# Block with gated mixers and a sparse mixture of experts: loads and helper matmuls of the expert and final stages put in another order

### What does this kernel compute?

```python
def hier_moe(h, w_rg, b_rg, w_re, b_re, w_e_gate, w_e_up, w_e_down):
    ...                                   # softmax over 4 groups, one group chosen, top 2 of its 8 experts
    combine = jax.nn.one_hot(gsel[..., 0], N_GROUPS, dtype=f32)[..., :, None] * exp_w[..., None, :]
    out = jnp.zeros_like(h)
    for gi in range(N_GROUPS):
        a = jnp.einsum('btd,edf->btef', h, w_e_gate[gi])
        u = jnp.einsum('btd,edf->btef', h, w_e_up[gi])
        act = jax.nn.silu(a) * u * combine[..., gi, :, None]
        out = out + jnp.einsum('btef,efd->btd', act, w_e_down[gi])
    return out
...
    x = x + g2 * hier_moe(h, ...)         # g2: one row for the prompt, one per new sequence
...
    y_prompt = rmsnorm(xp, final_norm)
    y_sample = rmsnorm(xs, final_norm)
```

### What was edited?

It touches the expert stage and the final stage, and the sums and weights stay the same.

- The prompt's gate row is no longer spread over 128 partitions by TensorE and copied by ScalarE, but loaded spread. The final norm row, which was loaded spread, is loaded as one row and spread by TensorE after step 8.
- The selection matrix of the last step's rows is made for three tiles before step 0 and for two behind the gate and up matmuls of step 0. The two choices are added on VectorE, and TensorE makes one transpose per tile, where it had two matmuls. ScalarE copies it after the first SiLU.
- Step 0's transposed tokens are copied in two halves, and its matmuls start after the first.
- The gate and up weights of the last two steps are loaded in halves (before: only those of the last), the last step's down weights after its gate and up weights, and then the residual rows of three tiles.
- The last step's rows are gated in two halves of 512 columns, each behind its half of the down matmuls.
- In the final stage all sums of kept rows come first, in an order by halves. The 64 new tokens' pairs lie on 128 partitions and are summed with one weight matrix of 128 x 64.

```diff
...
         sp.wait_ge(x2d, 2 * NT)
-        sp.dma_start(m.gp[0:1, :], m.mod_dram[0:1, 5 * D:]).then_inc(m.gate_row_loaded, 16)
+        sp.dma_start(m.gp[:, :], m.mod_dram[0, 5 * D:].partition_broadcast(128)).then_inc(m.gate_row_loaded, 16)
         sp.wait_ge(lmm, END)
...
                     load_gate_up(sp, m, ins, g, experts(g))
-                if s != ONCE and max(lo, WD_BUFS) <= d < hi:
+                if s == ONCE + 1:
+                    sp.wait_ge(dmm, ONCE + 1)
+                    sp.dma_start(m.fn[0:1, :], ins["final_norm"].rearrange("(a d) -> a d", a=1)).then_inc(norm_row, 16)
+                if s != ONCE and max(lo, WD_BUFS) <= d < hi and d != LAST:
                     sp.wait_ge(dmm, s + 1)
                     load_down(sp, m, ins, d, experts(d))
+                if g == LAST and lo == 0:
+                    sp.wait_ge(dmm, LAST - WD_BUFS + 1)
+                    load_down(sp, m, ins, LAST, experts(LAST))
+                    for t in range(SUMMED):
+                        sp.dma_start(m.x_again[t][:, :], m.x2_dram[tile_cols(t), :]).then_inc(m.x_again_loaded, 16)
             sp.wait_ge(gmm, hi if lo else hi - 2)
...
         a.activation(m.w[:, :, 1], m.w[:, :, 1], ACT.Exp).then_inc(ax, 1)
-        act.wait_ge(gate_spread, 1)
-        a.copy(m.gp[:, :].rearrange("p (a d) -> p a d", a=2), psum[:, 4:6, :]).then_inc(gate_kept, 1)
-        act.wait_ge(lmd, 1)
-        a.copy(m.rows_of[:, 0:SEQ], psum[:, 4, :])
-        a.copy(m.rows_of[:, SEQ:TOK], psum[:, 5, 0:TOK - SEQ]).then_inc(lkd, 1)
 
...
                 a.activation(sg[:, s % 2, :], psum[:, s % 2, 0:DE], ACT.Silu).then_inc(sgd, 1)
+                if s == 0:
+                    act.wait_ge(lmd, 1)
+                    a.copy(m.rows_of[:, 0:SEQ], psum[:, 4, :])
+                    a.copy(m.rows_of[:, SEQ:TOK], psum[:, 5, 0:TOK - SEQ]).then_inc(lkd, 1)
+                if s == LONE_AT:
+                    act.wait_ge(norm_spread, 1)
+                    a.copy(m.fn[:, :].rearrange("p (a d) -> p a d", a=2), psum[:, 2:4, :])
+                    a.copy(m.new_weight[:, :], psum[:, 7, 256:320]).then_inc(m.norm_kept, 1)
         all_steps(act, run)
...
                 pe.wait_ge(xev, s)
+            if s == LONE_AT + 2:
+                pe.wait_ge(m.norm_kept, 1)
             for c in range(KC):
                 last = te.transpose(psum[:, 2 + c // 4, 128 * (c % 4):128 * (c % 4) + 128], xg[:, s % 2, c::KC], m.ident[:, :])
+                if s == 0 and c == 3:
+                    last.then_inc(xtr_half, 1)
             last.then_inc(xtr, 1)
 
         def gate_up(s):
-            pe.wait_ge(*((m.gu_first_half, 64) if s == LAST else (m.gu_loaded[s % GU_BUFS], gu_count(s))))
-            pe.wait_ge(xev, s + 1)
+            halves = LAST - 1 <= s <= LAST
+            pe.wait_ge(*((m.gu_first_half[LAST - s], 64) if halves else (m.gu_loaded[s % GU_BUFS], gu_count(s))))
+            pe.wait_ge(*((xev, s + 1) if s else (xev_half, 1)))
             if s >= 2:
                 pe.wait_ge(acd, s - 1)
             for c in range(KC):
-                if s == LAST and c == KC // 2:
+                if s == 0 and c == 4:
+                    pe.wait_ge(xev, 1)
+                if halves and c == KC // 2:
                     pe.wait_ge(m.gu_loaded[s % GU_BUFS], gu_count(s))
...
             for hf in range(2):
+                if s == LAST and hf:
+                    last.then_inc(down_half, 1)
                 for c in range(2):
                     for u in range(1 if s == LONE_AT else 2):
                         last = te.matmul(psum[side(u), 4 + hf, :], aT[:, s % 2, c, side(u)], down_rows(s, u, c)[:, 512 * hf:512 * hf + 512],
                                          start=c == 0, stop=c == 1)
             last.then_inc(dmm, 1)
 
-        def rows_of_last():
-            pe.wait_ge(lwd, 1)
-            for t in range(NT):
-                n = ROWS[t]
-                for k in range(2):
-                    last = te.matmul(psum[:, 4 + t // 4, 128 * (t % 4):128 * (t % 4) + n], slot_rows[0:n, NT * k + POS[t], :], m.ident[0:n, 0:n],
-                                     start=k == 0, stop=k == 1)
-            last.then_inc(lmd, 1)
+        def rows_of_last(lo, hi):
+            for p in range(lo, hi):
+                t, n = ORDER[p], PROWS[p]
+                pe.wait_ge(lwd, p + 1)
+                last = te.transpose(psum[:, 4 + t // 4, 128 * (t % 4):128 * (t % 4) + n], slot_rows[0:n, p, :], m.ident[0:n, 0:n])
+            if hi == NT:
+                last.then_inc(lmd, 1)
+
+        def spread_norm():
+            pe.wait_ge(norm_row, 16)
+            pe.wait_ge(xev, LONE_AT + 2)
+            for hf in range(2):
+                last = te.matmul(psum[:, 2 + hf, :], m.one_row[0:1, :], m.fn[0:1, 512 * hf:512 * hf + 512], start=True, stop=True)
+            pe.wait_ge(m.diag_done, 1)
+            te.transpose(psum[:, 7, 256:320], m.new_pairs[:, :], m.ident[0:64, 0:64]).then_inc(norm_spread, 1)
 
...
 
-        def spread_gate():
-            pe.wait_ge(m.gate_row_loaded, 16)
-            for hf in range(2):
-                last = te.matmul(psum[:, 4 + hf, :], r.ones[0:1, :], m.gp[0:1, 512 * hf:512 * hf + 512], start=True, stop=True)
-            last.then_inc(gate_spread, 1)
-
         def run(lo, hi):
             if lo == 0:
-                spread_gate()
+                pe.wait_ge(h2ev, NT + 1)
+                rows_of_last(0, EARLY_POS)
             x_transposes(lo)
-            if lo == 0:
-                pe.wait_ge(gate_kept, 1)
-                rows_of_last()
             for s in range(lo, hi):
                 gate_up(s)
+                if s == 0:
+                    rows_of_last(EARLY_POS, NT)
                 if s == 1:
                     over_tables()
                 if s + 1 < hi:
                     x_transposes(s + 1)
                 act_transposes(s)
                 down(s)
+                if s == LONE_AT:
+                    spread_norm()
         all_steps(pe, run)
...
             tt(wl[:, :, :], r.onehot_step[:, :, :, block_pair(LAST)], m.w[:, :, :].rearrange("p t k -> p k t"), ALU.mult)
-            for i in range(2 * NT):
-                k, p = divmod(i, NT)
-                last = v.tensor_scalar(slot_rows[:, i, :], m.slots[:, :], value[:, i:i + 1], wl[:, k, p:p + 1], ALU.is_equal, ALU.mult)
-            last.then_inc(lwd, 1)
+            last_slots(0, EARLY_POS)
+
+        def last_slots(lo, hi):
+
+            def add(p):
+                dve.wait_ge(lwk, p + 1)
+                v.tensor_tensor(slot_rows[:, p, :], slot_rows[:, p, :], slot_rows[:, NT + p, :], ALU.add).then_inc(lwd, 1)
+            for p in range(lo, hi):
+                for k in range(2):
+                    i = NT * k + p
+                    last = v.tensor_scalar(slot_rows[:, i, :], m.slots[:, :], value[:, i:i + 1], wl[:, k, p:p + 1], ALU.is_equal, ALU.mult)
+                last.then_inc(lwk, 1)
+                if p > lo:
+                    add(p - 1)
+            add(hi - 1)
 
...
         def pair_diagonals():
-            for t in range(SUMMED, NT):
-                for k in range(2):
-                    last = v.tensor_scalar(m.diag[:, t - SUMMED, k, :], m.ident[:, :], m.w[:, POS[t], k:k + 1], None, ALU.mult)
+            for k in range(2):
+                for t in range(SUMMED, NT - 1):
+                    v.tensor_scalar(m.diag[:, t - SUMMED, k, :], m.ident[:, :], m.w[:, POS[t], k:k + 1], None, ALU.mult)
+                last = v.tensor_scalar(m.new_pairs[:, k::2], m.ident[0:64, 0:64], m.w[0:64, POS[4], k:k + 1], None, ALU.mult)
             last.then_inc(m.diag_done, 1)
 
+        def gate_last_rows(c):
+
+            for hf in range(2):
+                cols = slice(512 * hf, 512 * hf + 512)
+                dve.wait_ge(*((dmm, LAST + 1) if hf else (down_half, 1)))
+                v.scalar_tensor_tensor(m.y_last[:, cols], psum[:, 4 + hf, :], prompt[:, c:c + 1], m.gp[:, cols], ALU.mult, ALU.mult).then_inc(last_gated, 1)
+                dve.wait_ge(last_gated, hf + 1)
+                i = v.scalar_tensor_tensor(m.y_last[:, cols], psum[:, 4 + hf, :], other[:, c:c + 1], m.y_last[:, cols], ALU.mult, ALU.add)
+                i.then_inc(yev if hf else m.y_half, 1)
+
         def gate_rows(s):
-            dve.wait_ge(dmm, s + 1)
+            if s != LAST:
+                dve.wait_ge(dmm, s + 1)
             if s >= 2 and s != LAST:
                 dve.wait_ge(sct[s % 2], 16 * (s // 2 if s % 2 else even(s - 2)))
             c = block_pair(s)
             dve.wait_ge(masked, 2 if c < NE // 2 else 4)
-            rows = (m.y_last[:, :] if s == LAST else yo[:, s % 2, :]).rearrange("p (a d) -> p a d", a=2)
+            if s == LAST:
+                gate_last_rows(c)
+                return
+            rows = yo[:, s % 2, :].rearrange("p (a d) -> p a d", a=2)
             gate = m.gp[:, :].rearrange("p (a d) -> p a d", a=2)
```

(94 more changed lines are left out.)

### Where does the old version spend its time?

One profiled execution on the slowest core, in us unless ns is written; L12 is line 12 of the kernel. 1 busy time (PEld: TensorE's weight loads), 2 busy tenths in 40 slices (PEclk: granted clock), 3 DMA queues, 4 the chain that ended last, 5 costly groups with the idle time before them and its releaser, 6 DMA issues. The chain is left out here.

```text
span 1148.2 us, 15183 instructions
## 1 busy us (share of the span) xinstructions
PE 1066.7 (93%) x5897; PEld 702.2 (61%) x5897; DVE 606.6 (53%) x1191; ACT 237.0 (21%) x662; POOL 154.4 (13%) x305
## 2 busy tenths in 40 slices
PE   5999998999999999998999999999996999997786
PEld 3355777777777877788767777774554333332222
DVE  3123737467797668266857455454456533332327
ACT  3110010377731222266210101000111000000002
POOL 3000500011413100033110000010001111211001
PEclk9899998999999999899999999999996999998998
DMA  9986643053434325223466523247967999999976
GB/s 334 346 261 185 216 79 77 9 140 78 74 74 74 77 45 119 29 76 93 154 215 169 95 74 74 74 152 314 362 248 276 405 420 416 419 418 418 415 295 222
DMA packets 98600, 230.19 MB, mean 200 GB/s; under 512 B 21461, under 2 KB 40206, under 8 KB 86596
## 3 DMA queue, kind: packets, MB, share of 16 engines
q1 hardware_dynamic: 88744, 206.37, 54.5%
q10 hardware_dynamic: 4804, 13.27, 3.5%
q0 software_dynamic: 4976, 9.52, 2.3%
HBM read 210.08 MB, written 27.27 MB: 207 GB/s over the span
## 5 line engine op out<-in xcount | busy, mean ns | idle before, releaser
L2828 PE MATMUL ps<-w_gate_up,xT 128*64 128x512 f32 x528 | 126.8, 618 | 11.9 <-DMA w_gate_up<-w_e_up 11.9
L696 PE MATMUL ps<-hT,w_ring 128*128 128x288 f32 x384 | 97.3, 414 | 3.7 <-PEq L105 3.7
L2828 PEld LDWEIGHTS ps<-w_gate_up,xT 128*64 128x64 f32 x528 | 40.4, 143 | 94.7 <-issue 78.7
L696 PEld LDWEIGHTS ps<-hT,w_ring 128*128 128x128 f32 x384 | 73.7, 194 | 23.9 <-issue 4.0
L2850 PE MATMUL ps<-w_down,actT 128*64 128x512 f32 x248 | 60.1, 613 | 8.3 <-DVE actT L3027 8.3
L1346 PE MATMUL ps<-hT,w_ring 128*128 128x288 f32 x264 | 67.7, 406 | 0.0
L1631 DVE SCALAR_TENSOR_TENSOR conv_y<-z_staged,convT,conv_y 128x600 f32<-128x600 f32 x72 | 59.7, 842 | 9.1 <-ACT conv_y L1081 7.3
L1346 PEld LDWEIGHTS ps<-hT,w_ring 128*128 128x128 f32 x264 | 49.3, 190 | 13.2 <-issue 0.5
L3023 DVE TENSOR_TENSOR act<-silu_gate,ps 128x256 f32<-128x256 f32 x17 | 7.2, 421 | 92.9 <-ACT silu_gate L2806 92.9
L2806 ACT ACTIVATE silu_gate<-ps 128x256 f32<-128x256 f32 x17 | 6.5, 384 | 221.3 <-PE ps L2828 221.3
L2990 DVE SCALAR_TENSOR_TENSOR y_block<-ps,slot_of_prompt,g_prompt 128x1024 f32<-128x1024 f32 x16 | 20.5, 1284 | 43.6 <-PE ps L2850 43.6
(11 more groups left out here) (588 smaller groups left out, 2025.4 us busy)
## 6 DMA issues: line engine op xcount, KB each, us to landing
w_ring<-w_in SPq DMA_DIRECT2D x15, 2048.0 KB, 13.9
w_down<-w_e_down SPq DMA_DIRECT2D x30, 1024.0 KB, 19.3
w_gate_up<-w_e_gate SPq DMA_DIRECT2D x28, 1024.0 KB
w_gate_up<-w_e_up SPq DMA_DIRECT2D x28, 1024.0 KB
w_ada_slots<-w_ada SPq DMA_DIRECT2D x8, 2048.0 KB, 8.9
w_gate_up<-w_e_gate SPq DMA_DIRECT2D x10, 512.0 KB, 23.1
w_gate_up<-w_e_up SPq DMA_DIRECT2D x10, 512.0 KB, 24.6
pair_scratch<-zero_rows SPq DMA_DIRECT2D x1, 4608.0 KB, 17.5
```

Of the source, the lines that this page charges most:

```text
L696: last = nc.tensor.matmul(psum[:, bank + hf, 0:HALF], w[:, c, 128 * q:128 * q + 128], x[:, c, HALF * hf:HALF * hf + HALF], start=c == 0, s ...
L2828: last = te.matmul(psum[side(u), s % 2, :], xT[:, c, side(u)], gu[s % GU_BUFS][:, u, :, c, :], start=c == 0, stop=c == KC - 1)
```

### What were the times without the change?

| | before |
|---|---|
| time, median of 3 runs | 1148.34 us (1147.98 to 1152.19) |
| profiled execution, its own time | 1149.93 us |
| its span | 1148.2 us |
| TensorE, VectorE, ScalarE, GpSimd busy | 93%, 53%, 21%, 13% |
| mean granted clock of TensorE | 0.964 |
| moved by transfers, mean | 230.19 MB, 200 GB/s |
| transfers from 900 to 1000 us of the span | 419 GB/s, share 1.02 |
| transfers from 1060 to 1080 us | 419 GB/s, share 1.01 |
| the expert matmuls with gate and up (L2828) | 126.8 us busy; waits for their weights 11.9 us in four waits |

### Did it help?

New time over old: 0.9938, so faster.

Over 18 runs of each kernel the changed one took 1145.99 us in the median (1143.08 to 1148.49) and the one before 1152.18 us (1146.71 to 1158.14); the medians lie 6.2 us apart. The ratio of the two kernels is 0.9938, 95% interval 0.9924 to 0.9952, or 7.1 us (5.5 to 8.8) of the 1152.18. It is not the quotient of the two medians (0.9946), which lies inside the same interval. The profiled execution took 1146.43 us, its span is 1144.7 us. The two profiles lie 3.5 us apart (1148.2 and 1144.7), less than the medians do.

What follows compares the result with a forecast made beforehand. Transfers at 419 GB/s set the pace from the second expert step until shortly before the end. Savings of 2.5 + 4 + 1.3 + 1 = 8.8 us, less 0.5, gave 1140.0 us, range 1136.5 to 1145.

Steps and rivals of the forecast that it cites:

- The base: Starting time of the kernel before: 1148.34 us from three runs, off which the forecast took 8.3 us.
- First step, 2.5 us: First expert step: gate and up matmuls ahead of the kept rows' matmuls free the buffer earlier; whole stream keeps 2.5 us.
- the low clock: First expert step: granted clock 0.50 from 878 to 882, so part of that step may run slower.
- The step before the last, 4 us: Step before the last: its first half of matmuls runs while the second half lands, saving about 4 of 8.48 us.
- the last step's weights follow directly: Last expert step: its weights come directly after those of the step before, and its down weights are early enough.
- Gating in halves, 1.3 us: Last gating: in two halves, one pass over 512 columns each stays behind the matmuls, saving 1.3 of 2.6 us.
- Final stage, 1 us saved: Final stage: VectorE busy nearly throughout until 1134; kept sums first, fewer matmuls and no norm load save about 1 us.
- The kept rows' sums ahead of the pairs: Final stage: kept rows' sums first, one of three items that together take only about 1 us off.
- the larger spread of the gate row and new waits: Deduction from the summed gain: 0.5 us less for the gate row's larger spread and new waits.
- The way to slower: TensorE at low clock: first step 14 us, halves land together, final matmuls 5 us more: 1157 us; chance of slower 0.06.

### Why was the forecast nearly right in size and missed its range?

The forecast was 1140.0 us, range 1136.5 to 1145, and the kernel took 1145.99 us, faster as forecast but 1 us outside the range. Two of its steps failed: the base that it subtracted from, and the final stage, where it counted 1 us saved and 2.2 us were given back. Either one alone would have left the time inside the range (1152.18 - 8.3 = 1143.9 us, or 1148.34 - 6.2 = 1142.1 us). "Kept rows" below are the rows of the last expert step, which stay in SBUF; a "scatter" is GpSimd's write of a step's rows to HBM, from where the final stage loads them again as "pairs". Times of profiles are counted from the end of the routing.

**What made the kernel faster.** Above all, the last expert steps end earlier, because TensorE no longer waits for a whole 4 MB of gate and up weights in the step before the last. It starts on the first half, and the down weights of the last step no longer stand ahead of that step's gate and up weights. After the arrival of the last weights of the step before the last, 3.65 us of its matmuls were left instead of 8.48. The second part is the first step, whose gate and up matmuls were brought ahead of matmuls for the kept rows, so that the next loads were issued earlier. The kept rows were complete at 241.1 us instead of 249.1. With the first step put back they were 2.75 us later and the end 2.8 us later (ratio to the kernel before 0.9953 instead of 0.9938). With the step before the last loaded whole, 3.9 us later and the end 2.4 us later (0.9971). With the old order of the last loads, 4.6 us later and the end 3.3 us later (0.9958). The intervals of these ratios overlap, so the measured times do not tell the parts apart. Single profiles do, with a spread of about 1 us: with the same code up to that point, the kept rows were complete at 240.0 and at 241.1 us in two profiles. The halves put alone into the kernel before gave nothing (1.0014, interval 0.9996 to 1.0032), as TensorE then waited for the last step's weights. So halves and load order are one gain, not two.

**The base, the first step that failed.** The forecast took 8.3 us off the 1148.34 us of three runs, a ratio of 1140.0 / 1148.34 = 0.9927, which lies inside the measured interval of 0.9924 to 0.9952. But 18 runs of the kernel before had a median of 1152.18 us, 3.8 us more. Three runs that themselves spread by 4.2 us (1147.98 to 1152.19) did not fix the base, and the range of the forecast left no room for it. Much of the spread arises ahead of what the change touches: in eight profiles, of this kernel, the one before and six variants, the routing ended between 867.3 and 873.3 us. Of the change only the load of the gate row and one small memset stand ahead of that point, and both ends of this range are profiles that have them.

**First step, 2.5 us.** The forecast had the stream earlier by that: up to 4 us from the order of the matmuls, less something for the low clock. The next load was issued 2.7 us earlier, and the weights of the step before the last arrived 2.1 us earlier. In four other profiles with the new first step the load was issued 3.6 to 4.1 us earlier than in the kernel before. The low clock, which the forecast named, cost 9.09 - 7.02 = 2.07 us in the changed kernel's profile, and 0.6 to 1.1 us in those four. Right in its mechanism, and in size within the spread.

**The step before the last, 4 us.** The time from the arrival of the last weights to the end of the matmuls fell from 8.48 to 3.65 us, by 4.8. Right, a little small. The forecast said that the last step's weights follow directly; that depends on the load order, as the changed kernel with the old load order and the kernel before with the halves alone both show, and the forecast gave the order no price.

**Gating in halves, 1.3 us.** From the end of the gate and up matmuls of the step before the last to the complete kept rows it was 20.75 us and is 19.69, so 1.1 us. Right by the trace; no run took this part out alone. These three steps sum to 7.8 us in the forecast and to 8.0 us in the traces.

**Final stage, 1 us saved, the second step that failed.** The forecast took VectorE as busy nearly throughout this stage and let fewer and earlier matmuls shorten it; it had no term for the arrival of the pairs. It was 23.6 us from the complete kept rows to the end of the last row pass before, and 25.8 after: 2.2 us were given back instead of 1 saved. VectorE stood idle for 3.28 us after the kept rows, waiting for the pairs of the first tile, and for 1.14 us more for those of the second. Before, these were ready when the kept rows were, and VectorE waited 0.96 and 1.18 us for TensorE instead. So 4.4 us of waits came and 2.1 us went.

The pairs were late because the kept rows had moved by 8.0 us and the landing of the last scatter only by 3.8, though the scatter was issued 6.9 us earlier: it had been issued into a stream that was still running. GpSimd waited 3.84 us for the landing in the kernel before, with a mean share of the transfer engines of 0.31 over this wait, and 6.90 us in the changed one, with 0.59. In the kernel before with the halves alone, which has the old loads, the scatter was issued 4.1 us earlier than in the kernel before and landed 0.7 us earlier (wait 7.15 us, share 0.52). With the residual rows of three tiles (1.5 MB) taken out of the stream ahead of it, the scatter landed 3.0 us earlier than in the changed kernel and the first pair sum started 3.2 us earlier, 1.2 us behind the kept rows. But its scatter was also issued 1.1 us earlier; against a profile that issued it at the same time, with the rows in the stream, the landing came 1.7 us and the first pair sum 3.3 us earlier. Its wait was 5.01 us at a share of 0.26, longer than the 3.84 us at 0.31 of the kernel before. So the running stream is not all of the wait, and what the rest is no run shows. The Trainium skill, "DMA: Bandwidth & Descriptors", section "Queues, rings and completion order", says that a DMA engine takes turns between the queues that have work, a packet at a time. By that rule a scatter is slowed by a stream that is still running, and the waits above agree with it except for that rest.

The kept rows' sums ahead of the pairs, which the forecast counted on, were worth nothing: with TensorE's old order in the final stage the kernel was not slower (0.9923, interval 0.9891 to 0.9955), and the final stage took 25.8 us as well. Where the kept rows came later than in the changed kernel, the pairs were there, but VectorE waited for TensorE: 1.88 us with the step before the last loaded whole and 2.64 us with the old load order. These final stages took 24.2 and 24.5 us, which is why less reached the end than the kept rows lost.

**Not priced apart.** The norm row spread by TensorE with the transposed weight matrix (1.91 and 0.20 us, at 996.74 of the span, where later steps wait for weights anyway) and the new tokens' pairs on 128 partitions were taken out in no run, and the gate row loaded spread only together with the rest of the first step. The forecast made its gain 0.5 us smaller for the larger spread of the gate row and new waits; no run shows that term by itself.

The way to slower that the forecast named did not come about: the first step took 9.09 us and not 14, the two halves landed apart (TensorE waited 0.90 us between them), and the first matmuls on the kept rows took 5.39 us where the kernel before had 7.04.

Together: 8.0 us earlier at the kept rows, less 2.2 in the final stage, 5.8 us at the end. The medians are 6.2 us apart, and the interval of the ratio is 5.5 to 8.8 us of 1152.18.

### What carries over to other kernels?

When a chain behind a bandwidth-bound stream is pulled forward, check at once what the stream still has to deliver: halving one load paid only with the next loads reordered, and the gain was cut where a scatter and the loads behind it could not move along. Then look for the wait that is last now: in two of the profiles with the new first step (TensorE's old order in the final stage, residual rows late) the step before the last waited for no weights at all, and the last wait, of 3.50 and 3.54 us, was in the step ahead of it, whose weights are still loaded whole. Forecast a ratio, and take the range of the time from the spread of the base, which three runs do not show. To compare two single profiles, count from a common event just ahead of the change.

### What did the runs show of the hardware?

- The granted clock of a part that was not changed differs between executions. In the 100 us from 500 on, the changed kernel's profile and one variant's (the residual rows taken out of the stream):

```profile
500.00:600.00 100.00, 93.35 (x911) 75.30 (x911) 66.32 (x183) 42.33 (x127) 27.26 (x90) 0.97 0.42 128
```

```profile
500.00:600.00 100.00, 94.07 (x927) 75.62 (x926) 68.13 (x188) 42.05 (x126) 27.18 (x90) 1.00 0.44 138
```

  The third column from the right is the granted clock, 0.97 and 1.00. The three profiles with 1.00 there had the earliest ends of the routing, 867.3 to 868.8 us; the five with 0.97 had 870.9 to 873.3. The difference lies in two stretches of 20 us, from 540 and from 580: the granted clock was 0.91 in each in the changed kernel and 1.00 in the variant, at the same busy time of TensorE to within 0.7 us. Why the clock fell in some executions and not in others, no run shows, nor that it alone moves the end of the routing. The 0.50 from 878 to 882 in the first step is half of full speed. The Trainium skill, "TensorE: Matmul & The Clock Gate", Part 1 (the HAM clock gate), gives TensorE two levels, 1.2 GHz when it has been idle and 2.4 GHz when busy. The first step agrees with it: TensorE was busy for 1.22 of the 4 us before it.
- The first 12 matmuls on the kept rows took 5.39 us, at a granted clock of 1.00, in the three profiles in which TensorE had been idle for 0.9 to 1.7 us. In the five in which it had been idle for 3.5 to 4.7 us they took 6.80 to 8.07 us (kernel before: 3.66 idle, 7.04 us, mean clock 0.76; halves alone: 4.72 idle, 8.07 us, mean clock 0.66).
- In the run with whole weights for the step before the last, TensorE began these matmuls 3.53 us after its last one, though the first half of the kept rows was complete at 1110.79 and the matmuls began at 1114.38. The profile shows no releaser ("issue"). It was 4.10 and 4.16 us in the runs with the old load order and with the residual rows late, and 1.02 in the changed kernel. In these three long cases the pairs' loads had been issued 3.4 us or more before TensorE's last expert matmul ended. Whether that delays TensorE, no run tested.
